# The samples' token-major products as two 256-column halves on two sets of output partitions

### What does this kernel compute?

```python
proj = h @ w_in                      # split into q|k, v, gates, f, i, ...
...                                  # mLSTM on q, k, v; HGRN2 on f, i, q
u = sigmoid(gate_a) * y_a + sigmoid(gate_b) * y_b
x = x + u @ w_out
h2 = rmsnorm(x)
x = x + square(relu(h2 @ w_ff1)) @ w_ff2
```

### What was edited?

The sample's token-major products are cut into two halves of 256 output columns. The first goes to output partitions 0 to 63 and the second to 64 to 127 of the same bank, both in bank columns 0 to 255, and the two halves alternate for each of the 16 steps of the sum. The evacuations, by ScalarE and by VectorE, become two instructions, one for each half, and the bank is free after the second. The prompt's tiles keep their instructions.

```diff
+    pair = lambda g, i: psb[bank_of(g)][64 * i:64 * i + 64, 0:256]
...
         def toks(g, w, src, b, m, k0=0, k1=16):
             ins = None
+            if m == 64:
+                for kc in range(k0, k1):
+                    for i in range(2):
+                        ins = nc.tensor.matmul(pair(g, i), lhsT=src[:, kc, 0:64], rhs=w(kc, i * 256, (i + 1) * 256), start=(kc == 0), stop=(kc == 15))
+                return ins
             for kc in range(k0, k1):
...
-                nc.scalar.copy(out=st[0:T.rows, b, :], in_=PSF(bank_of(g), 0, 512, T.rows)).then_inc(*ad("free", g))
+                if T.p:
+                    nc.scalar.copy(out=st[:, b, :], in_=PSF(bank_of(g), 0, 512)).then_inc(*ad("free", g))
+                else:
+                    nc.scalar.copy(out=st[0:64, 0, 0:256], in_=pair(g, 0)).then_inc(*ad("half", g))
+                    nc.scalar.copy(out=st[0:64, 0, 256:512], in_=pair(g, 1)).then_inc(*ad("free", g))
...
-                TT(xa, PSF(bank_of(g), 0, 512, T.rows), xa, ALU.add).then_inc(*vd("free", g))
+                if T.p:
+                    TT(xa, PSF(bank_of(g), 0, 512), xa, ALU.add).then_inc(*vd("free", g))
+                else:
+                    TT(xa[:, 0:256], pair(g, 0), xa[:, 0:256], ALU.add).then_inc(*vd("half", g))
+                    TT(xa[:, 256:512], pair(g, 1), xa[:, 256:512], ALU.add).then_inc(*vd("free", g))
```

### What did one profiled run look like?

How to read it: one execution, slowest core, us unless ns; L and a number is a source line. 1 busy time by engine, 2 the same in 40 slices (tenths; PEclk the granted TensorE clock), 3 DMA queues, 4 the chain that set the end, 5 groups by cost and what they waited for, 6 DMA issues and landing times.

```text
span 4250.2 us, 59678 instructions; the slowest of 8 cores (4227.9 to 4250.2 us)
## 1 busy us (share of the span) xinstructions
PE 4033.7 (95%) x22402; PEld 1938.9 (46%) x22402; DVE 1352.2 (32%) x2519; ACT 1367.7 (32%) x2732; POOL 273.2 (6%) x517
## 2 busy tenths in 40 slices
PE   6989789999999999999999989979999999899999
PEld 3444344444454444444544434444444444444444
DVE  4435353324234432142344322224523312310012
ACT  4445455203333331124333321143434211122212
POOL 0000000000000000000000000000000000000000
PEclk9999899999999999999999999989999999999999
DMA  9998888997888889987888899858898897577775
GB/s 182 194 202 161 187 174 177 203 179 149 163 166 158 152 165 197 161 159 141 164 160 153 157 200 161 161 126 164 161 165 167 189 166 132 112 124 131 123 124 120
DMA packets 125265, 682.87 MB, mean 161 GB/s; under 512 B 15120, under 2 KB 37656, under 8 KB 51000
## 3 DMA queue, kind: packets, MB, share of 16 engines
q0 software_dynamic: 73872, 536.94, 74.3%
q1 hardware_dynamic: 32384, 120.43, 8.3%
q10 hardware_dynamic: 18728, 21.70, 1.9%
HBM read 1157.17 MB, written 58.74 MB: 286 GB/s over the span
## 4 chain that ended last, share of the span: by engine, by line
PE 81%; DMA 9%; ACT 4%; DVE 3%; issue 2%; ACTq 0%; POOL 0%; DVEq 0%; SPq 0%; POOLq 0%
PE psb L800 45%; PE psb L807 31%; DMA wslot<-wu 7%; DMA rr<-qS 1%; DMA iS<-aa 1%; PE psb L914 1%; DVE uh L1361 1%; PE psb L880 1%; DVE Cm L1361 1%; DVE rr L1360 1%; PE psb L831 1%; DMA xt<-xp 1%; ACT rq L1153 1%; ACT rr L1281 0%; DVE rr L1364 0%
## 5 line engine op out<-in xcount | busy, mean ns | idle before, releaser
L800 PE MATMUL psb<-ht,wslot 128*128 128x512 bf16 x4096 | 917.5, 385 | 54.1 <-DMA wslot<-wu 39.4
L800 PE MATMUL psb<-uh,wslot 128*128 128x512 bf16 x4096 | 905.0, 380 | 7.5 <-DVE uh L1360 4.2
L807 PE MATMUL psb<-wslot,aa 128*128 128x512 bf16 x4096 | 900.1, 379 | 1.2 <-ACT rr L1159 1.2
L800 PEld LDWEIGHTS psb<-ht,wslot 128*128 128x128 bf16 x4096 | 402.7, 99 | 548.6 <-issue 91.3
L800 PEld LDWEIGHTS psb<-uh,wslot 128*128 128x128 bf16 x4096 | 396.1, 98 | 475.5 <-issue 16.2
L807 PEld LDWEIGHTS psb<-wslot,aa 128*128 128x128 bf16 x4096 | 395.5, 98 | 470.0 <-issue 6.4
L1360 DVE TENSOR_TENSOR xt<-psb,xt 128x512 f32<-128x512 f32 x320 | 221.1, 691 | 953.3 <-PE psb L807 952.9
L1666 POOL DMA_DIRECT2D wslot<-wu x512 | 272.5, 537 | 3917.2 <-PE psb L800 2371.1
L1153 ACT ACTIVATE rq<-psb 128x512 f32<-128x512 f32 (+1 forms) x320 | 166.7, 521 | 690.2 <-PE psb L800 678.9
L1360 DVE TENSOR_TENSOR rr<-psb,aa 128x512 f32<-128x512 f32 x128 | 88.5, 691 | 521.3 <-PE psb L800 521.3
L1142 ACT ACTIVATE aa<-psb 128x512 f32<-128x512 f32 x128 | 76.4, 597 | 529.9 <-PE psb L800 529.9
(11 more groups left out here) (254 smaller groups left out, 2978.1 us busy)
## 6 DMA issues: line engine op xcount, KB each, us to landing
wslot<-wu POOLq DMA_DIRECT2D x512, 1024.0 KB, 14.8
xt<-xp SPq DMA_DIRECT2D x26, 1024.0 KB, 25.8
yp<-xt SPq DMA_DIRECT2D x12, 1024.0 KB, 13.0
ht<-hS SPq DMA_DIRECT2D x5, 2048.0 KB, 23.2
fS<-aa SPq DMA_DIRECT2D x8, 1024.0 KB, 16.5
rr<-fS ACTq DMA_DIRECT2D x16, 512.0 KB, 15.7
vS<-aa SPq DMA_DIRECT2D x8, 512.0 KB, 12.1
kS<-aa SPq DMA_DIRECT2D x8, 512.0 KB, 13.2
```

The costliest lines, as they stand in the source:

```text
L800: ins = nc.tensor.matmul(out, lhsT=w(kw0 + i, j * 128, (j + 1) * 128), rhs=src[:, :, kc, :] if src.blocked else src[:, kc, 0:n], start=(i ...
L807: ins = nc.tensor.matmul(PSF(bank_of(g), 0, 512, m), lhsT=src[:, b, kc, :] if src.blocked else src[:, kc, b * m:(b + 1) * m], rhs=w(kc, 0, ...
```

### How long did it take before?

| What | Value |
|---|---|
| time, median of 3 runs | 4251.61 us |
| profiled execution, its own time | 4251.2 us |
| its span, slowest core | 4250.2 us |
| spans of the 8 cores | 4227.9 to 4250.2 us |
| granted TensorE clock, mean of core 0 | 0.979 |
| TensorE (PE) busy | 4033.7 us, 95% |
| TensorE weight loads (PEld), overlapping PE | 1938.9 us, 46% |
| VectorE (DVE) busy | 1352.2 us, 32% |
| ScalarE (ACT) busy | 1367.7 us, 32% |
| weight transfers (q0), share of 16 engines' span | 74.3% |
| 3720 to 4171 us: PE busy, DMA share | 446.71 of 451 us, 0.74 |
| 4171 to 4242 us: PE busy, DMA share | 70.31 of 71 us, 0.47 |

### Faster or slower?

The edit saved 0.9% of the run time.

The kernel became faster: the ratio of its time to the time before is 0.991, with a 95% interval of 0.9885 to 0.9935. (The ratio leaves out executions in which one die ran at a lower clock, which happened to both kernels.) The profiled execution took 4209.35 us where that of before took 4251.2; its slowest core spans 4208.3 us instead of 4250.2, at the same mean granted clock, 0.979. The other cores moved alike: the mean of the eight spans went from 4238.8 to 4199.0 us.

What follows compares the result with a forecast made beforehand. TensorE was taken to bound the kernel wherever the sample's token-major products run; 4251.6 - 43.5 + 2.2 gave about 4210 us, forecast as 4211 us, 8 times in 10 between 4202 and 4245 us.

Steps and rivals of the forecast that it cites:

- The two halves run side by side: Sample's token-major products: paired halves on different output partitions overlap, about 113 ns a pair, saving 43.5 of 87.0 us.
- Nearly all of it lies on the path: Sample's products between prompt blocks: TensorE goes straight on and additions (0.68 us) hide, so nearly all 43.5 us count.
- The end gives 2.2 us back: Last 32 products: 3.5 us earlier, but VectorE scales the last prompt block until 4239.7 us, so some 2.2 are lost.
- The weight stream keeps up: Weight transfers during the stretches with the sample's products: they share 0.47 to 0.74 of the time, so they keep up.
- The strongest other side: Sample's products: halves run one after the other, 384 extra starts cost 12 us, ending at 4264 us; slower given 0.11.
- the middle case: Sample's products: pairs overlap but each pair's loads are exposed by 32 ns, saving about 31 us, ending near 4222 us.

### Why was the prediction right?

The main cause of the measured gain is that two products with 64 stationary columns each, sent to different output partitions and alternating in the queue, run side by side. Their starts lie 3 ns apart and a pair comes every 109 ns, where one product of 512 columns came every 216 ns; the sample's token-major products fell from 87.0 to 46.1 us busy, and the span of the slowest core from 4250.2 to 4208.3 us. With the same cut into halves and the same order, but both halves sent to the same output partitions, the products took 87.9 us and the kernel 1.0004 times its time before. That two sets of partitions alone are not enough showed where all 16 products of the first half were queued ahead of the 16 of the second: 75.2 us, and 0.9975 times the time before.

Point by point:

- *The two halves run side by side, so half of the 87.0 us goes, 43.5 us.* Right in mechanism, slightly too large: 40.9 us went. The sum halved the mean of 226 ns, which holds what does not halve, the first product's extra 24 ns and the pipeline's end in each of 24 groups. A group of one block fell by 1.70 us (3.64 to 1.94), and 24 times 1.70 is 40.8 us.
- *Nearly all of it lies on the path, since TensorE bounds these stretches.* Right: on the slowest core the stretch with the 20 groups of the residual additions became 33.8 us shorter (20 times 1.70 is 34.0), the one with the four of the input projection 7.6 us (6.8 by the same count), and no idle time came up before these products.
- *The end gives 2.2 us back, as VectorE is still scaling the last prompt block when the sample's products are done.* Right: TensorE's last product ends 44.3 us earlier (4241.58 to 4197.25), the last addition 41.9 us earlier (4242.37 to 4200.52), so about 2.5 us are lost there. The four half additions in a row take 1.77 us, where the prediction counted two of 0.68.
- *The weight stream keeps up.* Right: the idle time of TensorE that ended with the landing of a weight transfer was 49.0 us before and 50.1 us after.
- *The strongest other side: if the halves run one after the other, 384 extra starts cost 12 us, at 32 ns apiece.* Such a run was made, with the halves on one set of partitions, and the extra starts cost 0.9 us of TensorE's time: a load of 64 columns hides behind a product of 256. The price of 32 ns apiece, which also gave the middle case (halves side by side, but each pair's loads exposed, 4222 us), was too high.
- *About 4211 us.* The profiled execution took 4209.35 us; 4251.6 times the ratio of 0.991 is 4213. From the first of these products to the end the slowest core's span became 39.1 us shorter; the other 2.8 us of the 41.9 came ahead of anything that the change touches, where the cores differ by more than that among themselves. They happen to make up for the 2.6 us by which the overlap was sized too large, so a hit within 2 us is partly luck.

The Trainium skill ("TensorEngine Tiling (Array Packing)", section "Tiling Modes") says that tiles work independently and can load weights and multiply in parallel. The trace agrees: 640 loads of 64 columns were busy for 33.5 us on two sets of output partitions and for 68.4 us on one. The Trainium skill ("TensorEngine Tiling (Array Packing)", section "Performance Considerations") names column tiling by two for a stationary operand of at most 64 columns, which is the case here.

### What carries over to other kernels?

A product with 64 stationary columns took as long here as one with 128 (380 and 379 ns in the mean for 512 streamed columns), though it yields half as many outputs; the row of the 128-column products beside, before:

```profile
L807 PE MATMUL psb<-wslot,aa 128*128 128x512 bf16 x4096 | 900.1, 379 | 1.2 <-ACT rr L1159 1.2
```

Where a product has only 64 stationary columns, cut its streamed columns in two, send the halves to output partitions 0 to 63 and 64 to 127, and alternate them: here each group of 16 products went from 3.64 to 1.94 us for one more evacuation instruction, while queueing all 16 products of one half ahead of the other's kept only 11.8 of the 40.9 us. Fewer than 64 columns were not tried. Count what such a gain is worth at the end of the kernel separately, since the engine that consumes the last results may be the one that is late there.

### What did the runs show of the hardware?

- TensorE did not start products in the order of the program when a later one had its output partitions free. With 16 products of one half queued ahead of 16 of the other, the second half began 320 ns before the first half's last product started, in every group on all eight cores, and no product passed over more than three that had not started. The Trainium skill ("TensorE: Matmul & The Clock Gate", Part 3, "Packing small matmuls") says that products stay in program order in start and end. The starts in this run differ from that, and the measurement decides; as the records do not name the output partitions, it is inferred from the steps of 133 and then 109 ns that products on one set of them always kept.
- The two partners of a pair start 3 ns apart. The Trainium skill ("TensorE: Matmul & The Clock Gate", Part 3, "Packing small matmuls") has about 4 ns for each further tile in its model; the trace agrees to 1 ns.
- Two additions of 64 x 256 took 0.87 us when their inputs were on partitions 0 to 63 and 64 to 127, and 0.75 us when both read 0 to 63. What makes the difference was not looked into; it lies off the path except at the end of the kernel.
